# Gate and up weights of two rows per unit, and the gated product formed before the transpose, in a mixture-of-experts stage

## What was changed

Gate and up of two rows for each partition now make one unit, read by two transfers of 512 KB; an expert has four such units in place of two of gate and two of up, and the plan is as long as before. The moving operand of a matmul is 256 columns of gate and the same 256 of up. So gate and up values of the same hidden columns share PSUM partitions: partitions 0 to 63 hold hidden columns 0 to 255, partitions 64 to 127 the columns 256 to 511. ScalarE takes the silu from PSUM, VectorE multiplies it by up from PSUM into SBUF, TensorE turns the product by two transposes, and ScalarE copies the turned product to where down reads it.

```diff
--- before.py
+++ after.py
@@ -176,10 +176,9 @@
 def expert_units(a, l):
     found = []
     for e in range(N_EXP + 1):
-        for i in range(2 if e < N_EXP else 0):
-            for n in ("gate", "up"):
-                w = a["w_" + n][l, e].rearrange("(p k) n -> p k n", p=P)
-                found.append((f"{n} {e} {i} {l}", w[:, 4 * i:4 * i + 4, :], 4, 512))
+        for i in range(4 if e < N_EXP else 0):
+            both = [a["w_" + n][l, e].rearrange("(p k) n -> p k n", p=P)[:, 2 * i:2 * i + 2, :] for n in ("gate", "up")]
+            found.append((f"wide {e} {i} {l}", both, 4, 512))
         for i in range(2 if e > 0 else 0):
             w = a["w_down"][l, e - 1][256 * i:256 * i + 256, :]
             found.append((f"down {e - 1} {i} {l}", w.rearrange("(k p) n -> p k n", p=P), 2, D))
@@ -347,7 +346,7 @@
         assert len(place) == len(plan)
 
         def of_expert(name):
-            return name.startswith(("gate ", "up ", "down "))
+            return name.startswith(("wide ", "down "))
 
         N_PLACE = NRAW + 2 * NSPLIT + 6
         AT_A, AT_LOW, AT_HIGH, AT_PARAMS, AT_PLE, AT_GAINED = range(N_PLACE - 6, N_PLACE)
@@ -444,7 +443,12 @@
                              AT_HIGH: sig.at("ps", f"mla y {l}"), AT_PARAMS: sig.at("norm_dve", f"ln1 {l} new1"),
                              AT_PLE: sig.at("moe_dve", f"h and ple {l}"),
                              AT_GAINED: sig.at("norm_dve", f"ln1 {l} new1")}[u.raw])
-            sp.dma_start(u.whole, plan[u.u][1]).then_inc(*sig.landing(f"raw{u.raw}_loaded", u.u))
+            src = plan[u.u][1]
+            if u.name.startswith("wide "):
+                for i, part in enumerate(src):
+                    sp.dma_start(u.whole[:, 2 * i:2 * i + 2, :], part).then_inc(*sig.landing(f"raw{u.raw}_loaded", u.u))
+            else:
+                sp.dma_start(u.whole, src).then_inc(*sig.landing(f"raw{u.raw}_loaded", u.u))
 
         def split_scalar(act, u):
             act.wait_ge(*sig.at(f"raw{u.raw}_loaded", u.u))
@@ -1466,9 +1470,9 @@
 
         ple = mem(4096, 2 * D).rearrange("p (t n) -> p t n", t=NT)
         pT = mem(10752, 2 * S).rearrange("p (k s) -> p k s", k=2)
-        gate_up = [mem(9216 + 512 * i, 512) for i in range(2)]
+        hid_rows = [mem(9216 + 256 * i, 256) for i in range(2)]
         hid_e = [mem(10240 + 256 * i, 256).rearrange("p (k s) -> p k s", k=4) for i in range(2)]
-        sil = mem(10752, 256).rearrange("p (k s) -> p k s", k=4)
+        sil = [mem(9728 + 256 * i, 256) for i in range(2)]
         scT = mem(8192, S)
         sc, sel, slot, pick1, pick2, gate = (mem(8448 + 32 * i, 32).rearrange("p (t e) -> p t e", t=NT) for i in range(6))
         pairs = mem(8640, 48).rearrange("p (t e) -> p t e", t=NT)
@@ -1567,32 +1571,32 @@
             def gate_and_up(e_, i):
 
                 if i == 0:
-                    banks.take(pe, n_(f"gate up {e_}"), "act_took", among=4)
+                    banks.take(pe, n_(f"gate up {e_}"), "dve_took", among=4)
                 b = banks.of(n_(f"gate up {e_}"))
                 if e_ % GROUP == 0:
                     pe.wait_ge(*sig.at("act_took", n_(f"pick {e_ // GROUP} {2 * i}")))
                     pe.wait_ge(*sig.at("dve_took", n_(f"pick {e_ // GROUP} {2 * i + 1}")))
-                w = [loaded(pe, n_(f"{which} {e_} {i}")) for which in ("gate", "up")]
-                for k in range(4):
-                    x = x_e[e_ // GROUP % 2][:, 4 * i + k, e_ % GROUP, :]
-                    for j in range(2):
-                        last = pe.matmul(PS[SLOTS * j:SLOTS * j + SLOTS, b, :], x, w[j][:, k, :], start=i == k == 0,
-                                         stop=i == 1 and k == 3)
-                last.then_inc(*sig.mark("ps", n_(f"gate {e_} {i}")))
-                sig.also("ps", n_(f"up {e_} {i}"))
+                for q in (2 * i, 2 * i + 1):
+                    w = loaded(pe, n_(f"wide {e_} {q}")).rearrange("p (g k) n -> p g k n", g=2)
+                    for k in range(2):
+                        x = x_e[e_ // GROUP % 2][:, 2 * q + k, e_ % GROUP, :]
+                        for j in range(2):
+                            last = pe.matmul(PS[SLOTS * j:SLOTS * j + SLOTS, b, :].rearrange("p (g n) -> p g n", g=2), x,
+                                             w[:, :, k, S * j:S * j + S], start=q == k == 0, stop=q == 3 and k == 1)
+                    last.then_inc(*sig.mark("ps", n_(f"wide {e_} {q}")))
 
             def turn_hidden(e_):
 
-                b = banks.take(pe, n_(f"turn {e_}"), "dve_took", among=4)
-                pe.wait_ge(*sig.at("act_took", n_(f"gate up {e_}")))
-                for c in range(4):
-                    last = transpose(pe, PS[:, b, c * P:(c + 1) * P], gate_up[e_ % 2][:, c * P:(c + 1) * P])
+                b = banks.take(pe, n_(f"turn {e_}"), "act_took", among=4)
+                pe.wait_ge(*sig.at("dve_took", n_(f"gate up {e_}")))
+                for f in range(2):
+                    last = transpose(pe, PS[:, b, f * P:(f + 1) * P], hid_rows[e_ % 2][:, f * P:(f + 1) * P])
                 last.then_inc(*sig.mark("ps", n_(f"turn {e_}")))
 
             def down(e_):
 
                 b = banks.take(pe, n_(f"down {e_}"), "dve_took", among=4)
-                pe.wait_ge(*sig.at("dve_took", n_(f"hidden {e_}")))
+                pe.wait_ge(*sig.at("act_took", n_(f"turn {e_}")))
                 for i in range(2):
                     name = n_(f"down {e_} {i}")
                     w = loaded(pe, name)
@@ -1680,18 +1684,19 @@
                     act.wait_ge(*sig.at("ps", name))
                     act.activation(picked_to(group, kk), PS[:, banks.of(name), :], ACT.Copy).then_inc(*sig.mark("act_took", name))
 
-            def take_gate_up(e_):
-                name = n_(f"gate up {e_}")
-                act.wait_ge(*sig.at("ps", n_(f"up {e_} 1")))
-                act.activation(gate_up[e_ % 2], PS[:, banks.of(name), :], ACT.Copy).then_inc(*sig.mark("act_took", name))
+            def silu(e_):
+                act.wait_ge(*sig.at("ps", n_(f"wide {e_} 3")))
+                if e_ > 1:
+                    act.wait_ge(*sig.at("dve_took", n_(f"gate up {e_ - 2}")))
+                act.activation(sil[e_ % 2], PS[:, banks.of(n_(f"gate up {e_}")), 0:S], ACT.Silu).then_inc(
+                    *sig.mark("moe_act", n_(f"silu {e_}")))
 
             def turn_hidden(e_):
                 name = n_(f"turn {e_}")
                 act.wait_ge(*sig.at("ps", name))
-                if e_ > 0:
-                    act.wait_ge(*sig.at("dve_took", n_(f"turn {e_ - 1}")))
-                act.activation(sil, one_bank(banks.of(name), 4)[:, :, 0:SLOTS], ACT.Silu).then_inc(
-                    *sig.mark("moe_act", n_(f"silu {e_}")))
+                turned = PS[:, banks.of(name), 0:S].rearrange("p (f c s) -> p c f s", f=2, c=2)
+                act.activation(hid_e[e_ % 2].rearrange("p (c f) s -> p c f s", c=2), turned, ACT.Copy).then_inc(
+                    *sig.mark("act_took", name))
 
             def down(e_):
                 name = n_(f"down {e_}")
@@ -1708,7 +1713,7 @@
                 if e_ > 0:
                     turn_hidden(e_ - 1)
                 if e_ < N_EXP:
-                    take_gate_up(e_)
+                    silu(e_)
                     if e_ % GROUP == 2 and e_ + 2 < N_EXP:
                         pick(e_ // GROUP + 1)
                 if e_ == N_EXP - 1:
@@ -1827,12 +1832,13 @@
                 if group + 1 < N_EXP // GROUP:
                     hot_columns(group + 1)
 
-            def turn_hidden(e_):
-                name = n_(f"turn {e_}")
+            def multiply(e_):
+                name = n_(f"gate up {e_}")
                 dve.wait_ge(*sig.at("moe_act", n_(f"silu {e_}")))
-                dve.tensor_tensor(hid_e[e_ % 2], sil, one_bank(banks.of(name), 4)[:, :, SLOTS:P], ALU.mult).then_inc(
+                if e_ > 1:
+                    dve.wait_ge(*sig.at("ps", n_(f"turn {e_ - 2}")))
+                dve.tensor_tensor(hid_rows[e_ % 2], sil[e_ % 2], PS[:, banks.of(name), S:2 * S], ALU.mult).then_inc(
                     *sig.mark("dve_took", name))
-                sig.also("dve_took", n_(f"hidden {e_}"))
 
             def down(e_):
                 name = n_(f"down {e_}")
@@ -1849,10 +1855,10 @@
                 dve.scalar_tensor_tensor(h[:, t, :], h[:, t, :], ALPHA, ple[:, t, :], ALU.mult, ALU.add).then_inc(
                     *sig.mark("moe_dve", n_("h and ple")))
             for e_ in range(N_EXP + 1):
-                if e_ > 0:
-                    turn_hidden(e_ - 1)
                 if e_ % 2:
                     hot_rows(e_ - 1)
+                if e_ < N_EXP:
+                    multiply(e_)
                 if e_ < N_EXP and e_ % GROUP == 2 and e_ + 2 < N_EXP:
                     pick(e_ // GROUP + 1)
                 if e_ == N_EXP - 1:
```

## The program it belongs to

```python
def grouped_moe(h, router_w, router_b, w_gate, w_up, w_down):
    ...
    out = jnp.zeros_like(h)
    for e in range(N_EXPERTS):          # 16
        hid = jax.nn.silu(h @ w_gate[e]) * (h @ w_up[e])      # w_gate, w_up: 1024 x 512
        out = out + gate[..., e:e + 1] * (hid @ w_down[e])    # w_down: 512 x 1024
    return out
```

## Baseline

| | |
|---|---|
| time, median of 3 runs | 1755.83 us (1754.08 to 1756.33) |
| the profiled execution: its time, its span | 1757.7 us, 1756.5 us |
| TensorE (PE) busy | 1677.4 us, 96% of the span |
| VectorE (DVE), ScalarE (ACT) busy | 884.9 us, 715.6 us |
| chain that ended last | PE 85%, DMA 6%, DVE 5% |
| read from HBM | 409.54 MB |
| expert stages in the span | about 210 to 437 us and 600 to 838 us |

### Profiler output for the unedited kernel

The page is one execution under the profiler, slowest core; times in us unless marked ns, Lnnn a source line. Parts: engine busy times, 40 slices in busy tenths (PEclk is TensorE's granted clock), DMA queues, the critical chain, the costliest instruction groups (busy, mean ns, idle before and its releaser), DMA issues.

```text
span 1756.5 us, 25877 instructions
## 1 busy us (share of the span) xinstructions
PE 1677.4 (96%) x11072; PEld 1303.6 (74%) x11072; DVE 884.9 (50%) x1161; ACT 715.6 (41%) x1074; POOL 35.2 (2%) x56
## 2 busy tenths in 40 slices
PE   5899999997999999998899999999999999999998
PEld 5687844432987944343798999899989889989997
DVE  4786611112566721111566656655566475665555
ACT  3476411111466511111464434444446444444443
POOL 1000000000000000000001000000000100000000
PEclk9899999999999999999999999999999999999999
DMA  7435899998632999999554455555556436546552
GB/s 208 150 114 190 331 418 418 417 418 329 190 121 104 354 389 417 417 417 405 184 173 144 151 186 183 179 190 186 184 160 199 139 121 210 197 144 216 187 184 85
DMA packets 193111, 413.12 MB, mean 235 GB/s; under 512 B 16416, under 2 KB 130848, under 8 KB 176608
## 3 DMA queue, kind: packets, MB, share of 16 engines
q1 hardware_dynamic: 191904, 409.83, 64.9%
q10 hardware_dynamic: 1088, 1.57, 0.4%
HBM read 409.54 MB, written 1.84 MB: 234 GB/s over the span
## 4 chain that ended last, share of the span: by engine, by line
PE 85%; DMA 6%; DVE 5%; ACT 1%; issue 1%; SPq 1%; POOL 0%; ACTq 0%; DVEq 0%
PE PS L1579 11%; PE PS L481 11%; PE PS L485 10%; PE PS L482 10%; PE PS L489 8%; PE PS L492 8%; PE PS L493 8%; PE PS L1601 5%; DMA arena<-in_w_down 2%; PE PS L508 2%; PE PS L1554 2%; PE PS L1613 2%; DMA weights_at_hi<-in_w_down 2%; DVE weights_lo L461 1%; DMA weights_raw<-in_w_in 1%; DMA weights_raw<-in_w_up 1%
## 5 line engine op out<-in xcount | busy, mean ns | idle before, releaser
L461 DVE TENSOR_TENSOR weights_lo<-weights_raw,weights_hi 128x1024 fp32r<-128x1024 f32 x368 | 431.6, 1216 | 210.6 <-ACT weights_hi L454 210.1
L481 PE MATMUL PS<-hT_hi,weights_hi 128*128 128x256 f32 (+1 forms) x1488 | 423.8, 285 | 16.7 <-ACT weights_hi L454 11.3
L485 PE MATMUL PS<-hT_hi,weights_lo 128*128 128x256 f32 (+1 forms) x1488 | 421.0, 283 | 2.6 <-DVE weights_lo L461 2.4
L454 ACT ACTIVATE weights_hi<-weights_raw 128x1024 fp32r<-128x1024 f32 x368 | 365.5, 1044 | 141.9 <-PE PS L493 73.3
L482 PE MATMUL PS<-hT_lo,weights_hi 128*128 128x256 f32 (+1 forms) x1488 | 420.8, 283 | 0.0
L481 PEld LDWEIGHTS PS<-hT_hi,weights_hi 128*128 128x128 f32 (+1 forms) x1488 | 283.4, 190 | 23.8 <-issue 20.0
L485 PEld LDWEIGHTS PS<-hT_hi,weights_lo 128*128 128x128 f32 (+1 forms) x1488 | 283.1, 190 | 4.5 <-DVE weights_lo L461 3.9
L482 PEld LDWEIGHTS PS<-hT_lo,weights_hi 128*128 128x128 f32 (+1 forms) x1488 | 283.3, 190 | 1.8
L489 PE MATMUL PS<-weights_hi,opa_hi 128*128 128x512 f32 x384 | 152.8, 398 | 1.3 <-DVE opa_lo L691 1.1
L492 PE MATMUL PS<-weights_lo,opa_hi 128*128 128x512 f32 x384 | 152.0, 396 | 0.0
L493 PE MATMUL PS<-weights_hi,opa_lo 128*128 128x512 f32 x384 | 151.9, 396 | 0.0
(11 more groups left out here) (317 smaller groups left out, 2294.8 us busy)
## 6 DMA issues: line engine op xcount, KB each, us to landing
weights_raw<-in_w_in SPq DMA_DIRECT2D x80, 1024.0 KB, 5.8
weights_raw<-in_w_ff SPq DMA_DIRECT2D x64, 1024.0 KB, 5.2
arena<-in_w_up SPq DMA_DIRECT2D x24, 1024.0 KB, 21.1
arena<-in_w_down SPq DMA_DIRECT2D x24, 1024.0 KB, 16.1
arena<-in_w_gate SPq DMA_DIRECT2D x20, 1024.0 KB, 14.5
weights_at_hi<-in_w_gate SPq DMA_DIRECT2D x18, 1024.0 KB, 20.1
weights_at_lo<-in_w_up SPq DMA_DIRECT2D x18, 1024.0 KB, 19.0
weights_raw<-in_w_down SPq DMA_DIRECT2D x18, 1024.0 KB, 21.3
```

The source lines that it names most:

```text
L454: act.activation(u.flat[0][:, c:e], u.x[:, c:e], ACT.Copy).then_inc(*sig.mark("w_hi", u.u, i))
L461: dve.tensor_tensor(u.flat[1][:, c:e], u.x[:, c:e], u.flat[0][:, c:e].bitcast(F32), ALU.subtract).then_inc(*sig.mark("w_lo", u.u, i))
L481: pe.matmul(o, w[0], x[0], start=start, stop=False)
L485: return pe.matmul(o, w[1], x[0], start=False, stop=stop)
```

## Forecast, written ahead of the run

The prediction took the weight stream to bound the expert stages: plus 17 us for 4 KB packets, 2 to 3 us perhaps given back by finer units, transposes zero, sum plus 14 us, so 1769 us, range 1751 to 1778.

## Timing with the edit

About level: a run takes 0.29% more time than it did.

The change made the kernel slightly slower: 1761.49 us (median of 20 runs, 1754.91 to 1765.8) against 1755.70 us (20 runs) before, a ratio of 1.0029 with a 95% interval of 1.0022 to 1.0037. That is plus 5.1 us (3.9 to 6.5). Ratios and differences in this document go by all runs of both kernels; the two medians alone differ by 5.8 us. The forecast was 1769 us.

What follows compares the result with a forecast made beforehand.

Steps and rivals of the forecast that it cites:

- The stream bounds the expert stages: Expert stages: the weight stream sets their length, DMA busy share 1.02 at 417 GB/s; TensorE runs ahead on loaded units.
- the chain's DMA steps of 17 to 27 us: Expert stages, from 391.42 us: read as TensorE waiting 17.22, 18.30 and, in the second layer, 26.75 us for weight transfers.
- 9 us of saved TensorE work: Two of four transposes fewer per expert, 32 experts: saving comes out as longer waits for DMA, counted as zero.
- The cost of smaller pieces: Gate and up loads, full stretches of 453 us: 4 KB packets at 402 GB/s make the stream 3.7% longer, 17 us.
- The finer release: Tails of the expert stages: units released and awaited one by one may give back 2 to 3 us.
- The rival of the prediction: Expert stages: swing from down units' memory order, rate stays 417, finer release fills end dips, 1750 us; faster 0.17.

## Looking back

### Why the prediction had the direction right and the size wrong

The measured outcome is plus 5.1 us (medians 1761.49 against 1755.70 us, ratio 1.0029), where the forecast was 1769 us, plus 13 us. Its main cause is the size of the pieces in which gate and up weights are read: 4 KB for each partition where it was 8 KB. With these loads alone put into the kernel before, and its transposes, units and releases left as they were, the time rose by 0.31% (0.19 to 0.44%) and the rate in the full stretch fell from 417 to 409 GB/s, as in the changed kernel.

The two expert stages, from the first gate and up matmul to the landing of the last down transfer, each in one profiled execution; the last column is from all runs:

| kernel | first, us | second, us | both against before, us | time against before, us |
|---|---|---|---|---|
| before | 220.4 | 220.5 | | |
| the change | 223.3 | 222.6 | +5.0 | +5.1 (3.9 to 6.5) |
| before, with gate and up loaded in 4 KB pieces | 224.2 | 224.3 | +7.6 | +5.4 (3.3 to 7.7) |
| the change, units released in pairs | 222.8 | 224.2 | +6.1 | +7.9 (5.6 to 10.4) |
| the change, with four transposes again | 222.5 | 223.3 | +4.9 | +4.2 (2.6 to 6.0) |
| before, with down loaded in 8 KB pieces | 217.9 | 218.2 | -4.9 | -5.3 (-7.4 to -3.3) |

**The stream bounds the expert stages.** The prediction said that the weight stream and not TensorE sets the length of these stages, and it held. The DMA engines are full (share 1.02 to 1.03), each stage ends on a down transfer in both kernels, and two transposes for each expert added back to the changed kernel left it at 1761.73 us (ratio to the kernel before 1.0024, against 1.0029 without them). One reading in this step was wrong in its words: the prediction took the chain's DMA steps of 17 to 27 us for TensorE's waits. They are the time from issue to landing. TensorE stood idle for weights 8.0 us in all in the first stage before and 11.8 us after. The conclusion did not hang on it, since the stage ends when the last weights land.

**The transposes are worth nothing.** The prediction counted 9 us of saved TensorE work as zero. The chain shows 0.22 us saved for each expert (0.59 to 0.37 us), 7 us over 32. With the two transposes put back into the changed kernel, TensorE's waits for weights in the two stages fell from 22.5 to 15.2 us, by 7.3 us, and the time did not rise. So what the transposes gave had reappeared as waiting, as forecast.

**The cost of smaller pieces: the term that was mis-sized.** The prediction saw the rate swing between 398 and 426 GB/s with the period of an expert, took the low slices for the level of 4 KB pieces and the high ones for that of 8 KB, and came to 402 against 417 GB/s: 3.7% of 453 us, 17 us. With all gate, up and down weights in 4 KB pieces the rate is 409 GB/s, and with all in 8 KB pieces it is 421; a third at 409 and two thirds at 421 make the 417 of the kernel before. So the level of 402 was 7 GB/s too low, and the lowest slice (398) lay 11 GB/s below the level that it was taken for. The prediction went by the extremes of slices of 2.5 us. In the kernel before, the nine lowest of 24 such slices (300 to 360 us) average 406 GB/s and the others 422, close to the levels; and in the changed kernel, with 4 KB pieces only, such slices still run from 401 to 416 GB/s. The right ratio is 417/409, 2.0%, which on the same 453 us is 8.9 us. The base was too long as well: without the first 15 us of a stage, where the stream moved only 280 and 306 GB/s for ten of them, 206 us are left in each up to the last landing, 412 us, and 2.0% of these are 8.1 us. The loads alone made the two stages 7.6 us longer in the profiled execution. So the price of 17 us for the 4 KB pieces is the step that failed; it measured 5.4 us (3.3 to 7.7) in the times and 7.6 us in the stages.

By the Trainium skill, page "DMA: Bandwidth & Descriptors", section "Why small descriptors are slow (HBM only)", each packet carries a fixed overhead of about 3 cycles beside one beat for every 32 bytes. An estimate from that page is 262 cycles against 259 for the same 8 KB in two packets and in one, 1.2%. The traces agree in direction and show more, 421/409 or 2.9%, and the measurement decides; what else is in the 2.9% no run here shows.

**The finer release gives some back.** The prediction allowed 2 to 3 us, at the stages' ends. The effect is there, but at their beginnings. There TensorE must use a unit before its place can be loaded again, and a unit now comes free after 8 matmul instructions instead of two units after 16 (the trace has two for each matmul call of the source). From the first gate and up matmul the core moved 4.78 MB in 14.5 us of the first stage and 5.05 MB in 15 us of the second before, and 5.52 and 5.78 MB after: 1.5 MB more, which is 3.6 us at 409 GB/s. With the release in pairs put back into the changed kernel it was 5.15 and 5.01 MB. So 1.1 MB of this, 2.8 us, come from the finer release. The rest, 0.3 MB, is no gain: by 225 us after its start the kernel with the release in pairs had moved 45.86 MB in all and the kernel before 45.93 MB (the changed kernel 46.43). The time went to plus 0.45% (0.32 to 0.59%) over the kernel before, from plus 0.29% (0.22 to 0.37%): 2.8 us too, but the intervals overlap, and the stages of the one profiled execution got only 1.1 us longer. The effect on the stream is shown, its worth in time is not settled between 1 and 3 us.

**The sum.** With 8.1 us for the pieces and the prediction's own give-back of 3 us the sum is plus 5.1 us, inside the measured 3.9 to 6.5 us. In the stages of the profiled executions the same sum reads 7.6 for the loads alone less 2.6 for the rest of the change, 5.0 us. The give-back was right in size and wrong in place; the miss is that of the one term, the price of 4 KB pieces.

**What stays open.** In the times the loads alone cost 5.4 us (3.3 to 7.7), next to the 7.6 us of the stages in their one profiled execution, and the whole change costs the same, so by the times alone nothing is left for the release. The run with the release in pairs gives it about 2.8 us. At this precision, about 2 us, the two are not in conflict. The two runs that set the price of the pieces also change the order in which rows are read; the slices without a swing speak against the order, but no run changes it alone. A kernel with the compute order of the change and one-piece loads was not tried.

**The rival of the prediction**, that the swing comes from the order of the down rows in memory and not from the size of the pieces, would have left the rate at 417 GB/s. It fell to 409 GB/s with gate and up in 4 KB pieces and the down rows untouched, and with one size of piece everywhere the swing was gone.

### What to carry to other kernels

Where the weight stream is full, look first at what a change does to the pieces it is read in: here going from 8 to 4 KB for each partition cost 2.9% of the rate, and the reverse step on the down weights alone made the kernel before 0.30% faster (0.19 to 0.42%), which was to be had with no change but the order of the rows and of the transposed columns. Work taken off an engine that runs ahead of the stream came back as waiting (7 us of transposes). Take a level from the mean of a long stretch with one kind of traffic; the extremes of short slices in mixed traffic (398 and 431 GB/s) were wider than the levels (409 and 421 GB/s). Compare windows of two kernels from the start of the same work: here the second stage began 0.7 to 2.2 us later in the variants with 4 KB pieces.

### What the runs showed of the hardware

The size of a piece counts even at several KB: with all expert weights in 4 KB pieces the stream ran at 409 GB/s, with all in 8 KB pieces at 421 GB/s. An estimate from these two rates: if each of the 16 engines moves a sixteenth, 4096 B take 160.2 ns and 8192 B 311.3 ns, so a packet costs about 9 ns beside its bytes.

Transfers into 64 partitions were far slower than those into 128, though two of them were in the queue one behind the other: with gate and up split by partitions the kernel took 2128.95 us, and most slices of the stage ran at 200 to 232 GB/s while the DMA engines were busy throughout (share 1.02).

The Trainium skill, page "SBUF — State Buffer", section ""Can I just issue two DMAs to hit both halves?"", says that only one transfer over all 128 partitions reaches all 16 ports and that two for the halves do not add up. The run agrees that they do not add up: 240 GB/s between 240 and 380 us, where whole transfers gave 417. Which ports were reached no run here shows.
